# Two of four weight low parts per column group moved from VectorE to GpSimd in a split-precision layer

### What is the reference?

```python
h = _rmsnorm(x, attn_norm[l])          # x: 1024 tokens x 1024
z = h @ w_in[l]                        # 1024 x 1968
zq, zk, zv, zgate, zg, zcq, zckv, zkpe = jnp.split(z, split_pts, axis=-1)
...
q = (_rmsnorm(zcq, q_a_norm[l]) @ w_uq[l]).reshape(b_, s_, MLA_HEADS, MLA_NOPE + MLA_ROPE)
kv = (_rmsnorm(zckv, kv_a_norm[l]) @ w_ukv[l]).reshape(b_, s_, MLA_HEADS, MLA_NOPE + MLA_V)
...
q = _rmsnorm(q, q_head_norm[l])
k = _rmsnorm(k, k_head_norm[l])
```

### What does the change do?

`low_by_vector(n)` decides which engine makes the low part of weight piece n of groups 1 to 3. Before, VectorE made those of k-tiles 2, 3, 4 and 5 and GpSimd those of 0, 1, 6 and 7. After, VectorE makes those of 2 and 3, GpSimd all others. The same function sets the semaphore and the count on which the loads and TensorE wait (`low_made`), so these follow.

```diff
         def low_by_vector(n):
 
 
-            return KT <= n < KT * IN_GROUPS and n % KT in (2, 3, 4, 5)
+            return KT <= n < KT * IN_GROUPS and n % KT in (2, 3)
 
         def low_made(n):
```

### What did one profiled run look like?

The page is one execution under the profiler, slowest core; times in us unless marked ns, Lnnn a source line. Parts: engine busy times, 40 slices in busy tenths (PEclk is TensorE's granted clock), DMA queues, the critical chain, the costliest instruction groups (busy, mean ns, idle before and its releaser), DMA issues.

```text
span 1146.2 us, 15362 instructions
## 1 busy us (share of the span) xinstructions
PE 1117.8 (98%) x5630; PEld 909.5 (79%) x5630; DVE 791.2 (69%) x1128; ACT 468.7 (41%) x892; POOL 512.2 (45%) x417
## 2 busy tenths in 40 slices
PE   6999999899999999999999999999999999999998
PEld 5978888676766768887888888888877888888887
DVE  5566877657777662168587855685698988888863
ACT  5354644125566561156423323332424434344341
POOL 2332423213434372237754454445546565565562
PEclk9999999999999999999999999999999999999999
DMA  7232433271212115213443344331689784456632
GB/s 246 71 130 65 154 95 118 66 230 33 75 33 79 34 38 195 98 74 129 147 142 108 118 138 139 107 117 62 231 276 362 246 290 137 130 183 229 197 120 88
DMA packets 98345, 158.41 MB, mean 138 GB/s; under 512 B 9248, under 2 KB 38960, under 8 KB 98272
## 3 DMA queue, kind: packets, MB, share of 16 engines
q1 hardware_dynamic: 96720, 152.53, 39.9%
q10 hardware_dynamic: 1008, 3.67, 0.8%
q0 software_dynamic: 544, 1.24, 0.6%
HBM read 115.46 MB, written 41.94 MB: 137 GB/s over the span
## 4 chain that ended last, share of the span: by engine, by line
PE 83%; DVE 8%; POOL 3%; issue 3%; ACT 2%; DMA 1%; DVEq 0%; ACTq 0%; POOLq 0%
PE ps L1860 78%; PE ps L2096 2%; PE ps L1930 1%; POOL tx_lo L899 1%; DVE t_all L1632 1%; PE ps L1875 1%; DVE dr_lo L1632 1%; DMA gain<-in_attn_norm_dram 1%; DVE m_qk L1377 1%; POOL a_lo L899 1%; POOL h_rs L763 1%; POOL ua_lo L904 1%; PE ps L1998 0%; DVE stage L1632 0%; DVE xn L1308 0%
## 5 line engine op out<-in xcount | busy, mean ns | idle before, releaser
L1860 PE MATMUL ps<-dr_hi,dl_hi 128*128 128x512 f32 x448 | 174.6, 390 | 1.6 <-DVE dr_lo L1632 1.6
L1860 PE MATMUL ps<-dr_hi,dl_lo 128*128 128x512 f32 x448 | 174.4, 389 | 0.0
L1860 PE MATMUL ps<-dr_lo,dl_hi 128*128 128x512 f32 x448 | 174.4, 389 | 0.0
L904 POOL TENSOR_TENSOR ua_lo<-up_raw,ua_hi 128x1024 fp32r<-128x1024 f32 x46 | 116.7, 2540 | 116.6 <-ACT ua_hi L942 116.6
L928 POOL TENSOR_TENSOR dl_lo<-l_raw,dl_hi 128x512 fp32r<-128x512 f32 x64 | 101.3, 1607 | 70.2 <-ACT dl_hi L942 69.7
L1860 PE MATMUL ps<-wi_hi,a_hi 128*128 128x512 f32 (+1 forms) x256 | 101.1, 395 | 3.1 <-POOL wi_lo L774 1.7
L928 POOL TENSOR_TENSOR dl_lo<-s_all,dl_hi 128x512 fp32r<-128x512 f32 x48 | 75.1, 1586 | 58.5 <-ACT dl_hi L942 57.7
L1860 PEld LDWEIGHTS ps<-dr_hi,dl_hi 128*128 128x128 f32 x448 | 84.1, 188 | 20.1 <-issue 2.8
L1860 PE MATMUL ps<-a_hi,ua_hi 128*128 128x512 f32 x256 | 100.0, 390 | 0.1
L1860 PE MATMUL ps<-a_hi,ua_lo 128*128 128x512 f32 x256 | 99.7, 389 | 0.0
L1860 PE MATMUL ps<-a_lo,ua_hi 128*128 128x512 f32 x256 | 99.7, 389 | 0.0
(11 more groups left out here) (230 smaller groups left out, 2450.6 us busy)
## 6 DMA issues: line engine op xcount, KB each, us to landing
r_raw<-in_w_down_dram SPq DMA_DIRECT2D x144, 256.0 KB, 3.4
hidden<-stage SPq DMA_DIRECT2D x72, 256.0 KB, 2.0
up_raw<-in_w_up_dram SPq DMA_DIRECT2D x16, 1024.0 KB, 5.5
l_raw<-hidden SPq DMA_DIRECT2D x64, 256.0 KB, 3.4
raw<-in_w_in_dram SPq DMA_DIRECT2D x24, 256.0 KB, 3.3
z_gla<-z_stage SPq DMA_DIRECT2D x16, 256.0 KB, 2.0
raw<-in_w_out_dram SPq DMA_DIRECT2D x16, 256.0 KB, 6.7
xs<-in_x_dram SPq DMA_DIRECT2D x8, 512.0 KB, 7.9
```

Source lines behind the costliest of these rows:

```text
L904: pool.tensor_tensor(ua_lo[n % UP_RING][:, :, :], up_source(g, product), ua_hi[n % UP_RING][:, :, :].bitcast(F32), ALU.subtract).then_inc( ...
L1860: return pe.matmul(dst, lhsT, rhs, start=start, stop=stop, skip_group_check=onto)
```

### How fast was the old version?

| what | value |
|---|---|
| median of 3 runs | 1148.52 us (1146.55 to 1148.54) |
| the profiled execution's own time / its span | 1148.52 / 1146.2 us |
| PE busy | 1117.8 us, 98% |
| DVE (VectorE) busy | 791.2 us, 69% |
| POOL (GpSimd) busy | 512.2 us, 45% |
| ACT (ScalarE) busy | 468.7 us, 41% |
| chain that ended last | PE 83%, DVE 8%, POOL 3%, issue 3%, ACT 2%, DMA 1% |

### Faster or slower?

New time over old: 1.0059, so slower.

| | before | after |
|---|---|---|
| median | 1148.54 us (9 runs, 1146.55 to 1151.5) | 1155.71 us (9 runs, 1153.35 to 1160.35) |
| ratio | | 1.0059, 95% interval 1.0042 to 1.0077 |
| span of the profiled execution | 1146.2 us | 1152.7 us |
| PE / DVE / POOL busy | 1117.8 / 791.2 / 512.2 us | 1121.3 / 796.0 / 522.1 us |
| mean granted TensorE clock | 0.997 | 0.994 |

The kernel became 0.59% slower, about 7 us. VectorE has six subtractions fewer, and yet it is busy 4.8 us longer. GpSimd made only six more, of 1.27 us each when nothing is beside them (7.6 us), and is busy 9.9 us longer.

What follows compares the result with a forecast made beforehand. TensorE, busy 98% of the span, was taken as the bound, so only its waits count: 0.8 + 1.6 - 0.2 = +2.2 us on 1148.5 gave 1150.7 us, range 1147.8 to 1152.6.

Steps and rivals of the forecast that it cites:

- Where it acts: Three changes of input-column group: VectorE gives up 4.1 us, counting only where head norms hold TensorE; GpSimd gains 8.3 or more.
- First handover: GpSimd's piece 4 overlaps VectorE's pieces 2 and 3, delaying the last weight load; 0.8 us straight onto TensorE's wait.
- Second handover: GpSimd, free at 128.98, makes four low parts until near 137; overlaps slow VectorE; TensorE's head transposes move about 1.6 us.
- Third handover: VectorE starts head norms 1.37 us earlier, loses about 1.2 to overlap; TensorE's start at 206.93 moves by -0.2 us.

### Why was the prediction wrong: one overlap mis-sized, and the clock left out?

**The main cause.** GpSimd's added subtractions of 128x512 and VectorE's instructions beside them held each other up. At two of the three handovers from one group of columns to the next that made TensorE wait, and with more and longer waits TensorE lost about twice as much time to its half clock (8.0 us of a span, in the mean of ten runs, instead of 3.6 to 4.6). The change made at one handover at a time cost +2.9 us at the first, +3.3 us (ratio 1.0033) at the second and nothing (1.0002) at the third; the three ratios add up to the 1.0059 of the whole. With GpSimd's added subtractions cut from 512 columns to 8 (the rest of these low parts left out) and all else as in the changed kernel, the ratio was 0.9993.

**Where it acts: right.** The prediction said that the change acts only at the three handovers between groups of columns, and that VectorE's relief counts only where its head norms hold TensorE. The sum of the single handovers, 1.0060 against 1.0059, fits that, with about 0.0025 of noise in the sum.

**First handover, forecast +0.8 us, measured +2.9 us: the mis-sized term.** The chain was named: GpSimd's early subtractions slow VectorE's low parts of pieces 2 and 3, and the load of the last pieces waits for those. What was held up was not the low parts but two of the 15 rotary multiplies of 128x8 just ahead of them, for which the forecast had no term. The price of an overlap was here the length of the other engine's instruction, not of one's own. Two of the multiplies took 1.37 and 1.33 us instead of 0.23, the low parts began 2.05 us late (60.39 instead of 58.34), and so did the loads. The forecast let the load's delay go straight onto TensorE's wait; of 2.05 us, the waits took up 1.4 (0.47 to 1.84 us), and TensorE fell behind by 1.8 us in all. With the change at this handover alone, the mean span without the clock's loss (the span times the mean granted clock) rose by 2.1 us, and 1.7 us more, with a standard error of 0.7, went to the clock; the means add to more than the medians' +2.9 us, within the noise. With the rotary multiplies one block earlier, and GpSimd's four low parts where they were, the ratio fell from 1.0025 to 0.999, of which an unknown part is what the move alone would give the kernel before.

**Second handover, forecast +1.6 us, measured +3.3 us: the waits right, the clock missing.** The forecast was that GpSimd, free only at about 129 us, would make four low parts in a row until about 137, that two more overlaps would slow VectorE's head norms, and that TensorE's transposes of the heads would start 1.6 us late. They started 1.9 us late (136.91 to 138.79) behind VectorE multiplies that took 2.0 us longer in all, GpSimd ended at 136.8, and with the change at this handover alone the mean span without the clock's loss rose by 1.6 us. Not named were TensorE's two waits of 0.97 us for GpSimd's last low parts; they fell inside the same 1.9 us. The overlap makes GpSimd's row long: beside VectorE multiplies cut to 4 columns of each head's 96, the four took 5.04 us instead of 7.95, and TensorE did not wait for them. What the forecast lacked is what TensorE's clock did next. With the second of the two waits the granted clock fell to 0.50, until about 143.5 us: 3.4 us of TensorE's time, in the trace of the whole change and in that of this handover alone, and in no trace without these waits. In the mean of ten runs the clock's loss rose by 1.9 us, with a standard error of 0.7.

**Third handover, forecast -0.2 us, measured nothing clear of the noise (0.9988 to 1.0016): small, as forecast.** The gain and the loss nearly cancel, but the trace ends on the other side: VectorE's head norms started only 0.8 us earlier against TensorE's own progress, not 1.37, and their first multiply took 1.1 us longer (2.85 instead of 1.75), so TensorE's transposes came 0.3 us late.

**The sum.** Forecast: 0.8 + 1.6 - 0.2 = +2.2 us of waits. Measured by means of ten runs: 3.3 us of waits, where the miss is the first handover's 2.1 against 0.8, and 3.4 to 4.4 us of clock, which had no term at all. The range ended at 1152.6 us and the time was 1155.71. The clock's loss was visible before the change: in the trace before, the granted clock was 0.79 over 85 to 93 us and 0.51 over 208 to 210 us, the latter right behind TensorE's wait of 1.98 us for the heads. A forecast that adds waits to a TensorE that is busy 98% should have carried a term for it. The waits alone, at their measured 3.3 us, would have given 1151.8 us, inside the range; it is the clock that carried the time out of it.

**The mechanism.** The traces of GpSimd's subtractions beside VectorE's large multiplies fit one reading: whichever of the two engines starts first holds the other for its whole instruction. At the second handover GpSimd's subtraction started at 128.84 and took its usual 1.29 us, VectorE's 128x1536 multiply started at 128.91 and took 2.84, which is 1.76 plus most of one subtraction, and GpSimd's next, started at 130.10, took 2.81 us, until that multiply was done and its own 1.2 us were over. The small instructions pay the same price: a 128x8 multiply took 1.37 us and a 128x64 multiply 1.31 us, both about one GpSimd subtraction of 1.27 us. The Trainium skill, "SBUF — State Buffer", section "SBUF: two separate sides", states such a rule, for GpSimd against a VectorE instruction in a 2-port mode, or one with two SBUF inputs when GpSimd's reads SBUF: whichever "starts first gets the pair for the whole instruction; the other fully blocks". The large multiplies, with two SBUF inputs, agree with it by the numbers above. For the 128x8 multiplies, which read one tensor and a scalar, no run shows the mode, and the records do not tell who was first: the two that were held up are recorded as starting 0.04 and 0.01 us before GpSimd's subtractions, which took their usual 1.29 us.

**What stays open.** That the added waits cause the clock's loss is seen at the second handover, where the half clock comes and goes with them, and fits the means, in which the loss grows with the waits and is back where they are gone; no run adds a wait alone. For the first handover it is argued only: its 1.7 us have no place of their own. The stretch at half clock near 87 us in the trace before has no wait of TensorE right ahead of it; with the change at the first handover alone the loss there was about twice as much, and with the whole change, after the same waits, it was not there. How much of the gain of the earlier rotary multiplies the kernel before would have had too was not measured.

### What carries over to other kernels?

Before work moves from VectorE to GpSimd, list what VectorE runs at that very time, tiny instructions included: one can take as long as a whole GpSimd instruction (here 1.3 us for a multiply of eight columns), and what waits behind it, here a load, moves with it. A piece that is twice as slow on the other engine is harmless only if that engine is free when its input arrives; here it came out of the reciprocal roots at 129 us with four pieces in hand. Where TensorE is nearly always busy, a wait can cost more than its length: of the 7 us lost here, about half was time at half clock.

### What did the runs show of the hardware that was not expected?

- Most of the spread between runs of one kernel goes with the granted clock. Over 31 runs of the kernel before, the fastest three (1144.45 to 1145.68 us) had a mean clock of 1.000 and the slowest three (1150.74 to 1151.28 us) of 0.994. Over the 31 runs the spans range over 6.5 us, the spans times their clocks over 3.0 us.
- A VectorE multiply of 128x8 took 0.226 us alone and 1.37 us beside a GpSimd subtraction; a GpSimd subtraction of 128x512 took 1.27 us alone and up to 2.81 us.
